# Map and scale of the pooled groups folded into the even output projection, and halo rows' products on column quarters

**Profile.** One profiled execution on the slowest core, in us unless ns is written; L12 is line 12 of the kernel. 1 busy time (PEld: TensorE's weight loads), 2 busy tenths in 40 slices (PEclk: granted clock), 3 DMA queues, 4 the chain that ended last, 5 costly groups with the idle time before them and its releaser, 6 DMA issues.

```text
span 2671.4 us, 38134 instructions; the slowest of 8 cores (2657.3 to 2671.4 us)
## 1 busy us (share of the span) xinstructions
PE 2592.1 (97%) x13058; PEld 1235.6 (46%) x13058; DVE 1576.4 (59%) x2362; ACT 701.6 (26%) x1211; POOL 336.0 (13%) x549
## 2 busy tenths in 40 slices
PE   6999998999999999999999999999999999999998
PEld 3584643444444444444444444444444444444443
DVE  5422796753568554784637836488265855479722
ACT  4521213222232321322223222222223222131221
POOL 3101003101011010100101010101102001010100
PEclk9999999999999999999999999999999999999999
DMA  9797996996479764853647545465556646463342
GB/s 215 148 206 158 218 234 169 195 221 198 170 191 219 220 215 164 231 189 134 218 156 218 195 137 214 156 218 180 178 187 186 217 146 202 159 204 140 136 178 106
DMA packets 151724, 496.04 MB, mean 186 GB/s; under 512 B 85200, under 2 KB 85712, under 8 KB 108400
## 3 DMA queue, kind: packets, MB, share of 16 engines
q1 hardware_dynamic: 136704, 406.64, 45.1%
q0 software_dynamic: 14832, 86.96, 18.1%
HBM read 482.98 MB, written 63.96 MB: 205 GB/s over the span
## 4 chain that ended last, share of the span: by engine, by line
PE 91%; DMA 5%; DVE 1%; issue 1%; ACT 1%; POOL 1%; SPq 0%; DVEq 0%; POOLq 0%; ACTq 0%
PE ps L450 55%; PE ps L598 20%; PE ps L458 12%; DMA kept<-sb_wr 3%; DMA sb_wr<-w_units 2%; PE ps L618 2%; PE ps L442 1%; DMA sb_h<-x 0%; DVE sb_h L1097 0%; POOL sb_rsd L1373 0%; DVE sb_hnt L1040 0%; PE ps L518 0%; PE ps L497 0%; PE ps L481 0%; ACT sb_hnt L779 0%
## 5 line engine op out<-in xcount | busy, mean ns | idle before, releaser
L450 PE MATMUL ps<-sb_hA,sb_wr 128*128 128x512 bf16 (+1 forms) x4160 | 834.5, 362 | 2.3 <-DMA sb_hA<-sb_hnt 1.5
L450 PE MATMUL ps<-sb_hB,sb_wr 128*128 128x512 bf16 (+1 forms) x3200 | 693.7, 379 | 12.1 <-DMA sb_wr<-w_units 8.3
L1148 DVE SCALAR_TENSOR_TENSOR sb_acc<-sb_hc,sb_cw,sb_acc 128x512 f32<-128x512 bf16 x960 | 669.7, 748 | 0.0
L450 PEld LDWEIGHTS ps<-sb_hA,sb_wr 128*128 128x128 bf16 x4160 | 406.3, 98 | 421.8 <-issue 4.8
L598 PE MATMUL ps<-sb_wr,sb_actT 128*128 128x512 bf16 (+1 forms) x2634 | 582.0, 380 | 4.2 <-DVE sb_h L1097 3.4
L450 PEld LDWEIGHTS ps<-sb_hB,sb_wr 128*128 128x128 bf16 x3200 | 312.0, 98 | 386.2 <-issue 20.7
L1097 DVE TENSOR_TENSOR sb_h<-ps,sb_h 128x512 f32<-128x512 f32 (+1 forms) x260 | 166.7, 684 | 493.6 <-PE ps L598 382.1
L1111 DVE TENSOR_TENSOR sb_actT<-ps,sb_Fall 128x512 bf16<-128x512 f32 (+2 forms) x376 | 245.8, 654 | 347.2 <-PE ps L450 333.3
L866 ACT ACTIVATE sb_Fall<-ps 128x512 f32<-128x512 f32 (+2 forms) x376 | 214.1, 571 | 891.4 <-PE ps L450 669.5
L598 PEld LDWEIGHTS ps<-sb_wr,sb_actT 128*128 128x128 bf16 (+1 forms) x2634 | 255.3, 98 | 322.3 <-issue 24.8
L779 ACT ACTIVATE sb_hnt<-sb_h 128x1024 bf16<-128x1024 f32 x161 | 168.9, 1051 | 343.8 <-DVE sb_h L1097 336.1
(11 more groups left out here) (114 smaller groups left out, 1137.3 us busy)
## 6 DMA issues: line engine op xcount, KB each, us to landing
sb_wr<-kept SPq DMA_DIRECT2D x240, 1024.0 KB, 6.5
sb_wr<-w_units POOLq DMA_DIRECT2D x53, 1024.0 KB, 15.8
sb_wr<-kept SPq DMA_DIRECT2D x52, 896.0 KB, 5.4
kept<-sb_wr SPq DMA_DIRECT2D x36, 1024.0 KB, 15.2
sb_g<-grow SPq DMA_DIRECT2D x38, 512.0 KB, 9.7
sb_h<-x SPq DMA_DIRECT2D x33, 512.0 KB, 11.5
out<-sb_h POOLq DMA_DIRECT2D x28, 512.0 KB, 3.8
sb_wr<-w_units POOLq DMA_DIRECT2D x10, 896.0 KB, 11.3
```

The lines of the kernel that those rows point to most:

```text
L450: i = e.matmul(p[:, 0:n], view[:, k, oc * 128:(oc + 1) * 128], src[:, k, seg[0]:seg[1]], start=k == 0, stop=k == KC - 1)
L1148: e.scalar_tensor_tensor(out=acc[:, c, :], in0=src, scalar=col, in1=acc[:, c, :], op0=ALU.mult, op1=ALU.add).then_inc(*S.tap.up((t, c, j)))
```

**Old kernel.**

| what | us |
|---|---|
| median of 3 executions (2671.03 to 2672.99) | 2672.44 |
| the profiled execution's own time | 2672.98 |
| span of the profiled core (the slowest; all 2657.3 to 2671.4) | 2671.4 |
| TensorE busy | 2592.1 (97% of the span) |
| VectorE busy / ScalarE busy | 1576.4 (59%) / 701.6 (26%) |
| share of the chain that ended last on TensorE / on transfers | 91% / 5% |
| granted TensorE clock, mean of the core / in the stretch 80 to 100 us | 0.994 / 0.91 |

**Computes.**

```python
# mixer_b: pooled[g] = trailing mean over window g, minus identity   (4 groups of 128 channels)
y = jnp.einsum("bsgc,gcd->bsgd", pooled, w_pool).reshape(bsz, s, B_WIDTH)
yb = y * scale
h = h + jnp.concatenate([ya, yb], axis=-1) @ even_w_out     # 1024 x 1024
...
h = h + (silu(hn @ wg) * (hn @ wu)) @ wd                     # down projection: 2816 x 1024
```

**Patch.** The map of a group is multiplied once into the 128 rows of the output weights that belong to that group: the scale goes into the transposed map on VectorE (`wpool_scaled`), TensorE multiplies that by the group's rows of both loaded units, and ScalarE writes the products over those rows, before the unit is written to its kept copy. `pool_map` goes away on TensorE and ScalarE for all tiles. The map is loaded as fp32 by the sync engine's queue ahead of tile 1's rows, instead of by the converting queue.

The halo's products go, by k mod 4, to the four quarters of the array's columns and the four quarters of a bank's partitions; VectorE adds the four quarters to the halo rows one after another. In `ffn_down` they now stand behind the other blocks' products of each part.

```diff
+        def halo_mm(p, lhs, rhs, k, n):
+            q = slice(k % 4 * 32, k % 4 * 32 + 32)
+            return e.matmul(p[q, :], lhs, rhs, start=k < 4, stop=k >= n - 4)
...
-        def pool_map(t):
-            mix = mix_of(t)
-            for sg in esegs(t):
-                for g in range(4):
-                    p = take(("pm", t, sg, g))
-                    w.wait_ge(S.pooled, (t, NB - 1))
-                    i = e.matmul(p[:, 0:sg[1] - sg[0]], wpool[:, g, :], mix[:, 4 + g, sg[0]:sg[1]], start=True, stop=True)
-                    i.then_inc(*S.ps.up(("pm", t, sg, g)))
+        def fold(half, pos, view):
+            w.wait_ge(S.wpool, 0)
+            w.wait_ge(*loaded(pos))
+            for g in range(4):
+                p = take(("fold", half, g))
+                e.matmul(p[:], wpool[:, g, :], view[:, 4 + g, :], start=True,
+                         stop=True).then_inc(*S.ps.up(("fold", half, g)))
...
         def out_even(t, two):
             for b in blocks_of(t):
                 w.wait_ge(S.gated, (t, b))
-                w.wait_ge(S.mapped, (t, esegs(t)[-1], 3))
+                w.wait_ge(S.pooled, (t, b))
+                w.wait_ge(S.folded, (1, 3))
...
         # ffn_down, TensorE
                     for b, p in zip(blocks, ps):
-                        i = e.matmul(p[0:32 if b == H else 128, :], act_cols(lead, t, k, b), view[:, k - k0, :],
-                                     start=k == 0, stop=k == FC - 1)
+                        if b == H:
+                            continue
+                        i = e.matmul(p[:], act_cols(lead, t, k, b), view[:, k - k0, :], start=k == 0, stop=k == FC - 1)
...
+                for k in range(k0, k1) if blocks[0] == H else ():
+                    i = halo_mm(ps[0], act_cols(lead, t, k, H), view[:, k - k0, :], k, FC)
...
         # start of the program, TensorE
         two = [use(), use()]
-        pool_map(0)
         pooling()
-        pool_map(1)
+        for half, (pos, (view,)) in enumerate(two):
+            fold(half, pos, view)
...
         # steady state, TensorE
                     if part == 0:
                         pooling()
-                        pool_map(i + 2)
...
         # ScalarE
+        def fold(half, view):
+            for g in range(4):
+                group = ("fold", half, g)
+                w.wait_ge(S.ps, group)
+                e.activation(out=view[:, 4 + g, :], in_=bank(group)[:], func=AF.Copy).then_inc(*S.folded.up((half, g)))
...
         # VectorE, resid: halo
+                for q in range(4):
+                    if q > 0:
+                        w.wait_ge(S.resid, (group, q - 1))
+                    e.tensor_tensor(out=rows, in0=bank(group)[q * 32:(q + 1) * 32, :], in1=rows,
+                                    op=ALU.add).then_inc(*S.resid.up((group, q) if q < 3 else group))
...
         # VectorE, start
+        for g in range(4):
+            i = e.tensor_scalar(out=wpool[:, g, :], in0=wpool_f[:, g * 128:(g + 1) * 128], scalar1=avec[:, 8 + g:9 + g],
+                                scalar2=None, op0=ALU.mult)
+        i.then_inc(*S.wpool.up(0))
...
         # sync engine, before a unit is written to its kept copy
+                    if u[1] == "out0":
+                        w.wait_ge(S.folded, (int(u[3] > 0), 3))
```

More of the change, by code:

```diff
@@ L264, in build @@
     psb = [es.enter_context(nc.psum_tensor(f"ps{i}", [128, 512], F32)) for i in range(8)]
+    wpool_f = pb[:].rearrange("p r w -> p (r w)")[:, 0:1024].bitcast(F32)
     HALO128 = hb[2][:, 0, :]
@@ L309, in build @@
     S.pooled = signal("pooled")
-    S.mapped = signal("pool_mapped")
+    S.folded = signal("map_folded")
+    S.wpool = signal("wpool_scaled")
     S.wsT = signal("wsT_made")
@@ L452, in proj, with rows @@
             i.then_inc(*S.ps.up(group))
-        def rows(group, pos, view, lhs, np_=128):
+        def rows(group, pos, view, lhs):
             p = take(group)
@@ L457, in rows @@
             for k in range(KC):
-                i = e.matmul(p[0:np_, :], lhs(k), view[:, k, :], start=k == 0, stop=k == KC - 1)
+                i = e.matmul(p[:], lhs(k), view[:, k, :], start=k == 0, stop=k == KC - 1)
             i.then_inc(*S.ps.up(group))
+        def halo_mm(p, lhs, rhs, k, n):
+            q = slice(k % 4 * 32, k % 4 * 32 + 32)
+            return e.matmul(p[q, :], lhs, rhs, start=k < 4, stop=k >= n - 4)
         def even_rows(t, b):
@@ L537, in out_block @@
             for half, (pos, (view,)) in enumerate(two):
-                rows((kind, t, b, half), pos, view, lambda k: mix[:, k, c], 32 if b == H else 128)
+                if b == H:
+                    p = take((kind, t, b, half))
+                    w.wait_ge(*loaded(pos))
+                    for k in range(KC):
+                        i = halo_mm(p, mix[:, k, c], view[:, k, :], k, KC)
+                    i.then_inc(*S.ps.up((kind, t, b, half)))
+                else:
+                    rows((kind, t, b, half), pos, view, lambda k: mix[:, k, c])
         def out_even(t, two):
@@ L597, in ffn_down @@
                     for b, p in zip(blocks, ps):
-                        i = e.matmul(p[0:32 if b == H else 128, :], act_cols(lead, t, k, b), view[:, k - k0, :],
-                                     start=k == 0, stop=k == FC - 1)
+                        if b == H:
+                            continue
+                        i = e.matmul(p[:], act_cols(lead, t, k, b), view[:, k - k0, :], start=k == 0, stop=k == FC - 1)
                         if k == FC - 1:
                             i.then_inc(*S.ps.up(("dn", lead, t, half, b)))
+                for k in range(k0, k1) if blocks[0] == H else ():
+                    i = halo_mm(ps[0], act_cols(lead, t, k, H), view[:, k - k0, :], k, FC)
+                    if k == FC - 1:
+                        i.then_inc(*S.ps.up(("dn", lead, t, half, H)))
                 if part < 2:
@@ L605, in ffn_down @@
                 else:
-                    release(S.ps, ("dn", lead, t, half, NB - 1))
+                    release(S.ps, ("dn", lead, t, half, blocks[0] if blocks[0] == H else NB - 1))
                 yield part
@@ L617, in ffn_down_by_block @@
                         w.wait_ge(*made(lead, t, k))
-                        i = e.matmul(p[0:32 if b == H else 128, :], act_cols(lead, t, k, b), view[:, k - k0, :],
-                                     start=k == 0, stop=k == FC - 1)
+                        if b == H:
+                            i = halo_mm(p, act_cols(lead, t, k, b), view[:, k - k0, :], k, FC)
+                        else:
+                            i = e.matmul(p[:], act_cols(lead, t, k, b), view[:, k - k0, :], start=k == 0, stop=k == FC - 1)
                 i.then_inc(*S.ps.up(("dn", lead, t, half, b)))
@@ L778, in square @@
                 w.wait_ge(*hnt_taken[s])
+            if (t, gi, b) == (0, 1, H):
+                w.wait_ge(S.wpool, 0)
             e.activation(out=hnt[s][0:np_, :], in_=hap, func=AF.Square, scale=1.0 / 32,
@@ L839, in pooling @@
             empties(("pl", t, b), S.pooled, (t, b))
[L841 to L849, removed]
+        def fold(half, view):
[3 more added lines that the diff above has]
+                e.activation(out=view[:, 4 + g, :], in_=bank(group)[:], func=AF.Copy).then_inc(*S.folded.up((half, g)))
+                empties(group, S.folded, (half, g))
         def zs(t, left=None):
@@ L954, in act_program @@
         left = zs(1, zs(0))
-        pool_map(0)
         pooling(*left)
-        pool_map(1)
+        for half in range(2):
+            fold(half, unit_views(3 + half)[0])
         b0 = blocks_of(0)
@@ L1092, in resid @@
         def resid(group, t, b, half):
-            hap, np_ = h_of(t, b), 32 if b == H else 128
-            if b == H and group[0] == "o0":
+            rows = h_of(t, b)[:, half * 512:(half + 1) * 512]
+            w.wait_ge(S.ps, group)
+            if b == H:
                 w.wait_ge(S.x[9], H)
-            w.wait_ge(S.ps, group)
-            e.tensor_tensor(out=hap[:, half * 512:(half + 1) * 512], in0=bank(group)[0:np_, :],
-                            in1=hap[:, half * 512:(half + 1) * 512], op=ALU.add).then_inc(*S.resid.up(group))
+                for q in range(4):
[3 more added lines that the diff above has]
+                                    op=ALU.add).then_inc(*S.resid.up((group, q) if q < 3 else group))
+            else:
+                e.tensor_tensor(out=rows, in0=bank(group)[:], in1=rows, op=ALU.add).then_inc(*S.resid.up(group))
             empties(group, S.resid, group)
@@ L1440, in pool_program @@
             if i == 2:
-                e.dma_start(out=wpool[:].rearrange("p g d -> p (g d)"), in_=wpool_d.ap()).then_inc(*S.cc.up(0))
                 e.dma_start(out=pgen[:].rearrange("p g d -> p (g d)"), in_=pgen_d.ap()).then_inc(*S.cc.up(1))
@@ L1631, in sp_program @@
         e.dma_start(out=Fp[9][:, 0:128], in_=maskT_d.ap()).then_inc(*S.c.up(2))
+        e.dma_start(out=wpool_f, in_=wpool_d.ap()).then_inc(*S.c.up(3))
```

(2 more changed lines are left out.)

**Effect.** Run time went down by 0.79%.

The kernel takes 2652.53 us (median of 4 executions, 2651.2 to 2656.16) beside 2672.72 us before on the same chip: a ratio of 0.9921 with a 95% interval of 0.9898 to 0.9945. The predicted time was 2654 us, the range 2647 to 2664.

What follows compares the result with a forecast made beforehand. TensorE was taken to bound the kernel nearly everywhere, the start and first tiles also hanging on weight transfers. Gains 10.2 + 7 + 3 + 0.5 = 20.7 us, less 2 for transfers, gave 2654 us, range 2647 to 2664.

Steps and rivals of the forecast that it cites:

- Steady tiles: Six steady tiles: 24 map products (5.2 us) and six TensorE waits for the pooled copy (5.0 us) go, 10.2 us gained.
- Tile 0's down projection: Halo products grouped, four side by side: first half saves 7 us, second half, already grouped, saves 3 us.
- If the quarters had run in turn: Halo products on the four column quarters run one after another instead of side by side: about 2661 us, chance 0.25.
- First output projection: Twelve map products go, halo products shrink, fold copies and serial adds delay: net gain about 1 us, less 0.5 for map load.
- Transfers: From about 330 us the chain runs through transfers that keep weights; they take back 2 us of the gain.
- The strongest way to a slower end: Each quarter change costs 0.43 us: second half loses 4.8, copies and adds 5, transfers swallow most of the rest; about 2678 us.

**Why the prediction was right, and where a term was off.**

The main cause of the gain: TensorE's own program sets the end, and it became about 20 us shorter in two places. The six steady tiles lost 24 map products and six waits for the copy that fed them, 11.0 us on the mean of the 8 cores. Tile 0's down projection fell from 52.85 to 43.5 us, because the 32-column halo products no longer alternate with wide ones and run four side by side. Each part run alone gave its share (the fold 8.6 us, the halo's part 9.9 us), so neither hid the other. The forecast had both places and nearly the right size of each. Its terms were off by up to about 1 us each, in both directions; that their sum came within 2 us of the measured time is in part luck.

**Steady tiles: forecast 10.2 us, measured 11.0.** The reading was right: four products of 0.216 us per tile and one wait. The wait was sized by the idle time that the profile lists, 0.84 us per tile. It cost 0.98 us, by the run in which only the place of the map products changed. The listed idle time begins where the last pooling products are modelled to end, 0.25 us after their start, while without a wait the next product starts 0.11 us after it; the difference belongs to the wait too. Per tile the stretch from those pooling products to the next down product went from 1.95 to 0.10 us, and six of that are 11.1. With the map products only moved to a place where the copy was long there, the kernel was 4.8 us faster (0.8 to 8.8), 5.9 by its trace. So by the trace a little over half of this term was the wait, and could be had without the fold.

**Tile 0's down projection: forecast 10 us, measured 9.35.** The first half's 28.37 us for 110 products had been read as 88 wide ones at 0.216 us and 22 halo products at 0.43 us, twice the price, since they alternated with wide ones. The runs bear this out: grouped on one quarter they took 0.23 us each (8 in 1.83 us), and on four quarters 0.07 each (8 in 0.55 us). The granted clock was 1.00 in that stretch, so it isn't the half pace of a low clock. The starts of the products show where the price falls: before, a narrow product starts 0.31 us after the wide one ahead of it and the next wide one 0.32 us after the narrow one, beside 0.216 among wide ones, about 0.1 us for each change of width. The Trainium skill names both effects without a price, in its page TensorEngine Tiling (Array Packing), section Key Properties: a change of tiling mode drains the engine, and different tiles can run products in parallel. This case's trace agrees with both, with 0.43 us for an alternating product and 0.07 for one of four side by side; that it is a drain which costs the 0.1 us, no run shows. Grouping gave 4.2 us and the quarters 5.2. By halves, the first gave 7.5 us (28.37 to 20.9; forecast 7) and the second 1.9 (forecast 3). The shortfall of the second is the halo's norm: VectorE now makes four serial adds of about 0.77 us for each half, and TensorE stood 1.62 us for that norm there.

**If the quarters had run in turn: forecast 7 us worse.** They ran side by side, so this case didn't come up. The nearest run, all halo products on one quarter, was 3.5 us worse by the ratios, whose intervals overlap, and 5.2 us worse in the down projection by the traces. It isn't the same case: one quarter also needs one add instead of four, which takes the new waits for the halo's norm away.

**First output projection: forecast 1 us gained there, and 0.5 us lost before it; measured 0.3 gained and 0.5 lost.** The halo's 16 products shrank from 5.2 us to about 1 us on the profiled cores, as forecast. What failed is the size given to the serial adds: eight of them last 6.13 us, and TensorE stood 1.5 to 3.2 us for the halo's norm, where before no core waited. Nor did the half pace of the halo's first products, read as a part of the gain, go away with them. It was a low granted clock (0.76 from 85 to 90 us before), and after the change it fell on other products: from 85 to 105 us the mean clock is 0.91 after as before. On the core that stood 3.16 us the 16 products behind that wait took 5.31 us instead of 3.6. The gain of the quarters was off TensorE's path here: with all halo products on one quarter the stretch up to the down projection took 140.1 us, with four 139.9. The 0.5 us ahead of it fits the map's load: on the other chip the first pooling product came at 68.0 and 68.3 us in the two runs that load the map ahead of the rows, and at 67.5 and 67.6 in the two that don't.

**Transfers: forecast 2 us taken back; measured 0.9, and none with the halo's part alone.** The chain of waits before ran through transfers from 330 us on, which had been taken for a limit of their own. They are issued when TensorE frees a buffer, and moved with it: the four transfers start 2.44 us behind the start of the same group of products and last 74.7 us in both kernels, from 330.06 us before and from 322.00 after. With the halo's part alone, tile 0's layer-norm sums came 9 to 11 us earlier than in the two runs with the halo's products of before. The 0.9 us in that stretch isn't settled: without any change to it, it is 1 to 4 us longer on the other chip.

The strongest way to a slower end, that every change of quarter costs as much as a change between 32 and 128 columns, is refuted by the 0.07 us per product.

**What to carry to other kernels.**

Where a narrow product (32 columns) stands between wide ones, read its price from the length of the whole run of products, not from its count: here it cost twice a wide one, and grouping alone gave nearly half of what the quarters and grouping gave together (4.2 of 9.35 us). Four quarters side by side give less where something waits for their sum, since the adds that put them together go onto the path: they gave 5.2 us in the down projection, net of a wait of 1.62 us, and 0.2 us in the first output projection. A producer, a copy and a consumer that stand in sequence on the engine that sets the end cost a wait each time, and putting other work between them gets that wait back without changing the arithmetic (here 5.9 of 11.1 us by the traces).

**What the runs showed of the hardware.**

- Products on the four quarters of the columns run side by side: eight of 512 moving columns in 0.55 us, against 1.83 us on one quarter.
- Alternating between 32 and 128 columns of weights costs about 0.21 us per narrow product: 0.43 us each, (28.37 - 88 x 0.216) / 22, against 0.216 to 0.23 when grouped. Each change of width takes about 0.1 us of it: the next product starts 0.31 or 0.32 us after the last, instead of 0.216.
- A wait of 0.84 us that the profile lists for TensorE was worth 0.98 us: the end of the last product ahead of it, which would have been overlapped, comes on top.
- Near the start every core of the changed kernel ran for a while at half pace, the lower of the clock's two levels: the mean granted clock from 85 to 105 us is 0.91 on all eight. On one core this fell on the products behind a wait of 3.16 us for the halo's norm (granted clock 0.50 from 100.4 to 103.6 us, 16 products in 5.31 us instead of 3.6); on the other seven, which waited 1.5 to 2.0 us there, it had fallen on products behind an earlier wait of 3.00 us for the folds' copies.
